# Banded attention: a third projection ahead of the first norm's sums, rotations six products on, value products one unit behind the turning

## The edit

The sums of the first norm come 22 products on instead of 10. In group 0 a second query (q1) is projected in bank 3 ahead of that norm, so that k, q0 and q1 are evacuated together; the head norms of q0 and q1 then follow at 2 and 6 products. A rotation comes 6 products after its norm instead of 4. In the attention, unit i's softmax goes with the turning of unit i-1 and the value products of unit i-2 (before: i-1 for both). The step that copies out bank 7 stands at the end of the values' stream.

```diff
-    p.later(10, norm_finish)
+    p.later(22, norm_finish)
...
-                p.later(4, turn)
-            p.later(5 if (kind, j) == ("q", 0) else 2, norm)
+                p.later(6, turn)
+            p.later(at, norm)
+
+        todo = [("k", 0)] + [("q", j) for j in range(4)] + [("v", 0)]
+        if g == 0:
+            banks = [(b, p.this_bank(b, ("qkv_in", g, *todo[i]))) for i, b in enumerate((0, 1, 3))]
+            jobs = [("w_" + kind, "w_" + kind, j, got) for (kind, j), got in zip(todo, banks)]
+            yield from p.products(jobs[:2], "mix", ALL_K, a)
+            yield from p.products(jobs[2:], "mix", ALL_K, a)
+            for (kind, j), (b, _), s in zip(todo, banks, m):
+                evacuate(kind, j, b, s)
+            for i, ((kind, j), s) in enumerate(zip(todo[:3], m)):
+                if i == 0:
+                    head_norm(kind, j, s, 1)
+                else:
+                    p.later(4 * i - 2, lambda kind=kind, j=j, s=s: head_norm(kind, j, s, 2))
+            p.turn["qkv"] = 2
+            yield
+            todo = todo[3:]
+        for kind, j in todo:
+            nt = 4 * g + j if kind == "q" else g
+            got = p.bank(0, 2, ("qkv_in", g, kind, j))
+            yield from p.products([("w_" + kind, "w_" + kind, nt, got)], "mix", ALL_K, a)
...
+    def window_turns(g, i):
+        n, par = WINDOW_UNITS[i]
+        for cb in range(1 if n == 0 else 2):
+            key = (g, i, cb)
+            b, before = p.bank(5, 7, ("lo", "pt1", key))
+            p.add("turn1", *key, bank=b, before_bank=before)
+            moved[key] = p.next_of("pt", pt)
+            p.split("pt1", key, moved[key], ("bank", b), (("turned1", *key),), (("pv1", *key),), lo="dve")
+            yield
+
     def window_values(g, i):
...
+        for cb in range(width):
+            before = p.this_bank(7, ("att_lo", g, n)) if par == 0 and cb == 0 else ()
+            p.add("pv1", g, i, cb, buf=moved[g, i, cb], before_bank=before, first=par == 0 and cb == 0,
+                  last=par == 1 and cb == width - 1)
+            yield
         if par == 1:
             p.add("att_out", g, n, i=i)
...
-            vals = window_values(g, i - 1) if i > 0 else iter(())
+            streams = [window_softmax(g, i) if i < n else iter(()), window_values(g, i - 2) if i > 1 else iter(()),
+                       window_turns(g, i - 1) if 0 < i <= n else iter(())]
...
-    window_steps = 24 + 30
+    window_steps = 24 + 28
```

More of the change, by code:

```diff
@@ L377, in qkv_first, with evacuate, head_norm @@
     def qkv_first(g):
[L378 to L398, removed]
+        def evacuate(kind, j, bank, s):
+            p.add("qkv_in", g, kind, j, bank=bank, buf=s, before=p.take(s), before_bank=(("tile", "w_" + kind, 4 * g + j if kind == "q" else g),))
+        def head_norm(kind, j, s, at):
             head = (g, kind, j)
@@ L401, in qkv_first, with norm @@
             mom.square(s, (("qkv_in", *head),), None)
-            def norm(mom=mom, s=s, kind=kind, j=j, head=head):
+            def norm():
                 got = (2, p.this_bank(2, ("rstd" if kind == "k" else "log", mom.norm)))
@@ L415, in norm @@
                 p.later(2, scale)
-                p.later(4, turn)
-            p.later(5 if (kind, j) == ("q", 0) else 2, norm)
+                p.later(6, turn)
[20 more added lines that the diff above has]
+            yield from p.products([("w_" + kind, "w_" + kind, nt, got)], "mix", ALL_K, a)
+            s = p.next_of("qkv", m[0:3]) if kind != "v" else m[7]
+            evacuate(kind, j, got[0], s)
+            if kind == "v":
+                p.free[s] = (("qkv_in", g, kind, j),)
+            else:
+                head_norm(kind, j, s, 2)
             yield
@@ L432, in window_softmax @@
         yield
+    moved = {}
+    def window_turns(g, i):
[7 more added lines that the diff above has]
+            yield
     def window_values(g, i):
@@ L436, in window_values @@
         width = 1 if n == 0 else 2
[L437 to L452, removed]
+        for cb in range(width):
[3 more added lines that the diff above has]
+            yield
         if par == 1:
             p.add("att_out", g, n, i=i)
-        yield
     def window_attention(g):
-        for i in range(len(WINDOW_UNITS) + 1):
-            soft = window_softmax(g, i) if i < len(WINDOW_UNITS) else iter(())
+        n = len(WINDOW_UNITS)
+        for i in range(n + 2):
             if i == 1:
@@ L466, in window_attention @@
                 going = False
-                for s in (soft, vals):
+                for s in streams:
                     if next(s, "end") != "end":
```

## What the kernel has to compute

```python
h = _rmsnorm(x, g_mix[l])
z = h @ w_in[l]
x_rnn, g_rnn, q, k, v, gate_a, gate_b = jnp.split(z, SPLIT_IDX, axis=-1)
...
y_b = _sliding_window_attention(q, k, v, q_gain[l], k_gain[l], sinks[l], cos, sin) @ w_attn_proj[l]
# q and k: rms norm of each head, gain, rotary turn; then softmax over a band with the sink, times v
```

## Where the time went without the edit

| | |
|---|---|
| median of 3 executions | 2550.27 us (2546.57 to 2551.68) |
| profiled execution: its own time, and its span | 2550.54 us, 2549.2 us |
| TensorE matmul busy | 2379.3 us (93%) |
| VectorE, ScalarE, GpSimd busy | 1121.4, 1057.8, 1108.5 us |
| mean granted TensorE clock | 0.974 of full |

### Profiler output for the unedited kernel

The page is one execution under the profiler, slowest core; times in us unless marked ns, Lnnn a source line. Parts: engine busy times, 40 slices in busy tenths (PEclk is TensorE's granted clock), DMA queues, the critical chain, the costliest instruction groups (busy, mean ns, idle before and its releaser), DMA issues.

```text
span 2549.2 us, 27261 instructions
## 1 busy us (share of the span) xinstructions
PE 2379.3 (93%) x10316; PEld 1870.9 (73%) x10316; DVE 1121.4 (44%) x1890; ACT 1057.8 (41%) x1687; POOL 1108.5 (43%) x551
## 2 busy tenths in 40 slices
PE   5889998999999998997789999999899999999998
PEld 3657776888888885665667888887666667888886
DVE  3667376332231234555665323125466655222235
ACT  4444266433332343444444423234355554323234
POOL 5332355555444455232234434444544444444452
PEclk8999998999999999998999999999999999999999
DMA  3111222333233232111011323332211112333231
GB/s 133 42 33 50 83 75 72 102 99 108 92 95 107 94 96 75 34 46 42 25 36 60 112 90 107 99 100 76 75 56 51 50 58 83 104 95 99 91 101 65
DMA packets 56721, 198.29 MB, mean 78 GB/s; under 512 B 6416, under 2 KB 6928, under 8 KB 56592
## 3 DMA queue, kind: packets, MB, share of 16 engines
q1 hardware_dynamic: 55296, 194.28, 24.5%
q10 hardware_dynamic: 1296, 2.27, 0.2%
HBM read 194.43 MB, written 2.10 MB: 77 GB/s over the span
## 4 chain that ended last, share of the span: by engine, by line
PE 63%; DVE 19%; ACT 11%; issue 3%; POOL 3%; DMA 0%; DVEq 0%; ACTq 0%; POOLq 0%
PE bank L1189 20%; PE bank L1191 20%; PE bank L1190 20%; DVE stats_sb L1712 2%; ACT w_hi L1332 2%; POOL w_lo L1847 2%; PE bank L1195 2%; DVE t_tiles L1721 1%; DVE pt_lo L1535 1%; DVE t_tiles L1701 1%; ACT t_tiles L1382 1%; ACT pt_hi L1357 1%; PE bank L1233 1%; ACT x_resid L1481 1%; DVE x_resid L1771 1%
## 5 line engine op out<-in xcount | busy, mean ns | idle before, releaser
L1847 POOL TENSOR_TENSOR w_lo<-w_raw,w_hi 128x1024 fp32r<-128x1024 f32 x359 | 863.6, 2409 | 1086.4 <-ACT w_hi L1332 1049.8
L1189 PE MATMUL bank<-a_hi,w_hi 128*128 128x512 f32 x1512 | 619.3, 410 | 29.9 <-POOL a_lo L1875 12.5
L1191 PE MATMUL bank<-a_hi,w_lo 128*128 128x512 f32 x1512 | 598.2, 396 | 0.0
L1190 PE MATMUL bank<-a_lo,w_hi 128*128 128x512 f32 x1512 | 598.1, 396 | 0.0
L1189 PE MATMUL bank<-h_hi,w_hi 128*128 128x512 f32 x1296 | 517.7, 399 | 14.8 <-ACT w_hi L1332 5.4
L1191 PE MATMUL bank<-h_hi,w_lo 128*128 128x512 f32 x1296 | 506.5, 391 | 0.0
L1190 PE MATMUL bank<-h_lo,w_hi 128*128 128x512 f32 x1296 | 506.4, 391 | 0.0
L1332 ACT ACTIVATE w_hi<-w_raw 128x1024 fp32r<-128x1024 f32 x339 | 354.9, 1050 | 325.4 <-PE bank L1191 304.4
L1189 PEld LDWEIGHTS bank<-a_hi,w_hi 128*128 128x128 f32 x1512 | 289.8, 192 | 107.3 <-issue 36.6
L1191 PEld LDWEIGHTS bank<-a_hi,w_lo 128*128 128x128 f32 x1512 | 288.9, 191 | 62.4
L1190 PEld LDWEIGHTS bank<-a_lo,w_hi 128*128 128x128 f32 x1512 | 289.9, 192 | 59.7 <-issue 4.4
(11 more groups left out here) (291 smaller groups left out, 2697.1 us busy)
## 6 DMA issues: line engine op xcount, KB each, us to landing
w_raw<-in_weights SPq DMA_DIRECT2D x359, 512.0 KB, 3.5
x_resid<-in_x ACTq DMA_DIRECT2D x8, 256.0 KB, 9.5
out<-x_resid SPq DMA_DIRECT2D x8, 256.0 KB, 2.0
m_tiles<-in_p SPq DMA_DIRECT2D x6, 256.0 KB, 3.8
mats<-in_mats SPq DMA_DIRECT2D x1, 320.0 KB, 8.4
cos_sb<-in_rope SPq DMA_DIRECT2D x1, 256.0 KB, 9.1
sin_sb<-in_rope SPq DMA_DIRECT2D x1, 256.0 KB, 10.0
t_tiles<-in_positions SPq DMA_DIRECT2D x1, 256.0 KB, 3.8
```

The source lines that it names most:

```text
L1189: pe.matmul(out, w_parts[0], x_parts[0], start=start, stop=False)
L1190: pe.matmul(out, w_parts[0], x_parts[1], start=False, stop=False)
L1191: return pe.matmul(out, w_parts[1], x_parts[0], start=False, stop=stop)
L1847: pool.tensor_tensor(lo, raw[:, x % RAW_SLOTS, :], f32(hi), ALU.subtract).then_inc(*up("w_rest", "w_lo", x))
```

## Timing with the edit

Run time went up by 0.52%.

The changed kernel takes 2564.49 us (median of 4 executions, 2563.27 to 2566.11) against 2550.58 us before, measured beside it: a ratio of 1.0052 with a 95% interval of 1.0035 to 1.0069. It is slower, by 14 us; 2541 us were forecast.

What follows compares the result with a forecast made beforehand. Only the first 260 us change; there TensorE is busiest and loses time waiting, in its own order, for values from VectorE, ScalarE and GpSimd. Start 5 plus attention 8 minus 4 gives 9 us: 2541 us, range 2529 to 2552 us.

Steps and rivals of the forecast that it cites:

- The start breaks even up to the norm's sums, and later rotations and norms win 5 us behind it.: Start: sums move from 30 to about 40 us at break-even; later rotations and head norms gain 5 us after new waits.
- Two more products of distance remove most of the rotation's waits.: Attention: rotations wait 5.1 us, most of it removed; counted with the turned parts' wait as 8 of 14 us.
- One unit more of distance removes nearly all of the wait for the turned parts.: Attention: value products wait 9.2 us, nearly all removed; counted with the rotations' waits as 8 of 14 us.
- Bank 7's copy costs six places at 0.7 us each, 4 us.: Attention: next value product must wait for bank 7's copy behind a unit's probabilities; six places, about 0.7 us each, 4 us.
- The clock: Start: the slow clock behind the 4.4 + 1.6 us of waits counted within the 5 us gain; no attention term.
- The way to the other side: Start and attention: late sums cost 10 us, bank 7 copies 2 us at six places, against 9 us; about 2556 us; slower 0.14.
- a start 10 us later: Start, in the case for slower: late first sums delay k's chain by their 10 us with nothing won back.

## Afterwards

### Why the prediction was wrong

The change made the kernel 14 us slower (2564.5 us against 2550.6 us); 9 us faster was forecast. The main cause is two places in the plan that the change brought along, not the two ideas themselves. First, group 1's rotations, 6 products behind their norm in place of 4, fall on the first product of the next projection, where the plan has just put the rounding of a weight chunk: with that figure changed alone (for both groups) the kernel took 2558.2 us against 2549.9 us, and at 5 products 2547.9 us. Second, bank 7, in which the value products are summed, is copied out only behind the next unit's probabilities, and the next value product waits for that copy: with the copy moved right behind its last product the changed kernel took 2556.2 us. With both put right it took 2546.5 us, 17 to 18 us less than the changed kernel. Most of the loss lies in group 0's attention, and there little of it is waiting: TensorE idles 3 us longer, and is busy 9.4 us longer with the same matmuls at a mean granted clock of 0.83 in place of 0.93.

- **"The start breaks even up to the norm's sums, and later rotations and norms win 5 us behind it."** The first half held: the gap before q1's products was 7.0 us, and the sums started at 40.5 us for 40 forecast. The gain was 1.3 us (first scores at 78.2 us in place of 79.5). Behind the norm's sums TensorE still waited 2.6, 1.6, 1.5, 1.2, 0.9 and 0.4 us, 8 us in all, where 3 us had been allowed. With the rotations left at 4 and the attention as before, the new start even lost a little: 2552.9 us against 2549.9 us.
- **"Two more products of distance remove most of the rotation's waits."** This step failed by the sign of its effect. With the rotations 6 products behind as the only change, their own waits did fall, from 7.9 to 2.6 us, but the value products' wait for the turned parts rose from 9.2 to 17.7 us, and the kernel lost 8 us. The step took distance as a quantity and did not count the place: seven counted products to a projection, so 2 + 6 lands behind the chunk. It had read that a chunk's low part takes 2.35 us on GpSimd, and used it for the start only. In the changed kernel a rotation behind a chunk held ScalarE for 4.58 us at 171 to 176 us, and with it everything behind it in the plan.
- **"One unit more of distance removes nearly all of the wait for the turned parts."** True by its letter: 9.2 us before, none after. But a wait in an engine's order is not gone when its releaser is: VectorE and ScalarE kept the same chain of work, and TensorE now waited at other steps of it: it idled 19.1 us in group 0's attention against 16.1 us before.
- **"Bank 7's copy costs six places at 0.7 us each, 4 us."** The mechanism was right and named, its size was not. With the value products one unit later as the only change there were indeed six such places, at 9.7 us; in the changed kernel 11.3 us in four, the longest 4.7 us. The 0.7 us are about the copy's own length (0.69 us on VectorE) and leave out the wait for ScalarE and for the probabilities ahead of it.
- **The clock was left out of the attention's sum.** The prediction counted it at the start and put it at nothing here; by size it is the largest part of the loss. In the changed kernel waits of 4.0, 3.4 and 4.7 us, and also some of 2.1 and 2.2 us, had a stretch at half clock behind them. Over group 0's attention the clock's shortfall is about 7 us before and 19 us after (for each stretch its length times one minus its granted clock, summed). The idle time itself explains 3 us of the 12.5 us which that stretch lost.
- **The way to the other side** that the prediction named (2556 us) put the copies of bank 7 at 12 us, near the 11.3 us of waits measured, and did not have the rotations at all. Its other term, a start 10 us later, did not come: the first scores came 1.3 us earlier. Nor do its terms give 2556 us: 10 and 12 us against 9 us won are 13 us, about 2563 us, and that this is near the measured time is luck. The range (2529 to 2552 us) allowed for sizes, but not for a term of the other sign.

The three parts alone (value products later, rotations later, new start) cost about 6, 8 and 3 us beside the kernel before, 17 us, against 14 us together: a sum within the noise of some 3 us for each. In group 0's attention the first two parts divide alike: value products later, 2.1 us more idle and 5.8 us more busy; rotations later, 2.8 and 5.0 us. That the lower clock follows from the waits fits all of these profiles, but it is not shown: no run held the waits and changed the clock.

### What to carry to other kernels

Where each engine works through one common order, ask of a step that is moved which step stands right ahead of it on each engine it uses, and count to that place. "Later" is not a quantity: rotations 5 products behind their norm, in place of 4, gained about 1 us, and 6 cost 8 us. When a stage is moved one unit back, move the step that frees its buffer with it, so that nothing with a wait of its own stands between the last use and the release. And price a wait with the clock that comes behind it: here 3 us more of idle time came with a stretch 12.5 us longer.

### What the runs showed of the hardware

What a wait does to the clock could not be told from its length alone. Behind the wait of 2.63 us that ended at 170.27 us in the kernel before, it stayed at 1.00; in the kernel after it was at 0.50 from 108 to 112 us, behind a wait of only 2.11 us that ended at 105.07 us; behind that of 4.68 us that ended at 179.33 us in the kernel after, it was the lower level (0.5, that is 1.2 GHz of 2.4) for nearly six us. The first and the last by the busy times by stretch, first before, then after:

```profile
170.00:173.00 3.00, 2.25 (x11) 1.70 (x12) 2.82 (x6) 0.56 (x1) 1.40 (x2) 1.00 0.17 27
173.00:178.00 5.00, 4.06 (x19) 2.68 (x17) 2.80 (x5) 1.71 (x3) 2.43 (x2) 1.00 0.23 88
```

```profile
178.00:184.00 6.00, 4.67 (x13) 3.79 (x14) 2.08 (x5) 1.15 (x3) 1.28 (x1) 0.52 0.00 0
184.00:188.00 4.00, 4.00 (x18) 3.22 (x18) 1.23 (x2) 0.60 (x1) 0.00 (x0) 0.87 0.00 0
```

The Trainium skill, "TensorE: Matmul & The Clock Gate", section "HAM oscillation — how this bites in real kernels", describes the same thing for waits on transfers: in a kernel whose groups of matmuls are parted by such waits, TensorE falls back to half rate in each of them and starts the next group slow. This case's traces agree for the two longest waits of the changed stretch (0.52 from 178 to 184 us, around the end of the 4.68 us wait; and behind the start's 7.0 us matmuls took 0.63 us in place of 0.39 us until 38.2 us), with the waits made here by VectorE, ScalarE and GpSimd and not by transfers; they do not for the 2.63 us wait, behind which the clock stayed at 1.00.
